# A two-block transformer kernel: one-pass mask products and alternating score banks in block one

### Which function is being tuned?

```python
z = jnp.einsum('bqhd,bkhd->bhqk', qblk, kf) * scale
mask = kpos[None, :] < qpos[:, None]
log_keep = jnp.where(mask, jax.nn.log_sigmoid(-z), 0.0)
after = lax.cumsum(log_keep, axis=3, reverse=True) - log_keep
a = jnp.where(mask, jnp.exp(jax.nn.log_sigmoid(z) + after), 0.0)
out = jnp.einsum('bhqk,bkhd->bqhd', a, vf)
```

### What does the change do?

Four edits, all in block one.

1. The mask constants and the identity get copies of the type `float32r`: `mask_r` lies on the masks' own place in `cst`, `ident_r` in an unused end of `mtmp`. DVE writes both at the start, PE waits once for `masks_ready`. All mask products use them. The masks' value is -2^100 in place of -1e30.
2. `z_scores` and `keep_sums` of unit u use the same two banks, 3 and 4 for even u and 5 and 6 for odd u. So `keep_sums(u)` waits for `sp_done` of its own unit ahead of its first matmul, which overwrites the scores, and `z_scores(u)` waits for `a_exp` of unit u-2.
3. In PE's loop `z_scores(u)` stands behind the piece and behind `high_pair`, ahead of `group_sum`.
4. ACT and DVE read the banks of the unit's parity.

```diff
@@ SBUF views
+        mask_r, ident_r = sb("mask_r", 53248 + C_CAUS, 2 * P, F32R), sb("ident_r", 56784 + 64, P, F32R)[:]
+        caus_r, prev_r = mask_r[:, 0:P], mask_r[:, P:2 * P]
@@ PE, start
             pe.wait_ge(consts_loaded, 32)
+            pe.wait_ge(masks_ready, 2)
@@ PE, scores
-                            pe.matmul(ps[3 + e][:, 0:P], ident, cst[:, C_PREV:C_PREV + P], start=False, stop=False)
-                        pe.matmul(ps[3 + e][:, w - P:w], ident, cst[:, C_CAUS:C_CAUS + P], start=False, stop=True).then_inc(sm["sc_ready"], 1)
+                            pe.matmul(ps[3 + e][:, 0:P], ident_r, prev_r, start=False, stop=False)
+                        pe.matmul(ps[3 + e][:, w - P:w], ident_r, caus_r, start=False, stop=True).then_inc(sm["sc_ready"], 1)
@@ PE, stick-breaking units
+        def z_banks(u):
+            first = 3 + 2 * (u % 2)
+            return ps[first:first + 2]
-                    for bank in banks:
-                        mm = pe.matmul(bank[:, 0:P], ident, cst[:, C_PREV:C_PREV + P], start=False, stop=stop)
+                    for bank in z_banks(u):
+                        mm = pe.matmul(bank[:, 0:P], ident_r, prev_r, start=False, stop=stop)
                 def z_scores(u):
-                    pe.wait_ge(*at("sp_done", u)) if u else pe.wait_ge(*at("p_exp", TN))
-                    masked_scores(u, ps[3:5], True).then_inc(sm["z_ready"], 1)
+                    if u >= 2:
+                        pe.wait_ge(*at("a_exp", u - 1))
+                    else:
+                        pe.wait_ge(*at(("p_exp", "pt_copied")[u], TN))
+                    masked_scores(u, True).then_inc(sm["z_ready"], 1)
                 def keep_sums(u):
-                    pe.wait_ge(*at("a_exp", u)) if u else pe.wait_ge(*at("pt_copied", TN))
-                    masked_scores(u, ps[5:7], False)
                     pe.wait_ge(*at("sp_done", u + 1))
-                    for e, bank in enumerate(ps[5:7]):
+                    masked_scores(u, False)
+                    for e, bank in enumerate(z_banks(u)):
                 for u in range(1, len(U) + 1):
-                    if u < len(U):
-                        z_scores(u)
                     if pieces:
                         piece()
...
                     elif u == 8:
                         high_pair(range(2, 4))
+                    if u < len(U):
+                        z_scores(u)
@@ ACT (DVE's softplus the same way)
-                        lz, z = lz_both(u, w), z_both(w)
+                        lz, z = lz_both(u, w), z_both(u, w)
-                        nc.scalar.activation(both(a_t, k), wz_both(T - k * P), ACT.Exp).then_inc(sm["a_exp"], 1)
+                        nc.scalar.activation(both(a_t, k), z_both(u - 1, T - k * P), ACT.Exp).then_inc(sm["a_exp"], 1)
@@ DVE, start
+            nc.vector.tensor_copy(ident_r, ident).then_inc(masks_ready, 1)
+            nc.vector.tensor_copy(mask_r[:], cst[:, C_CAUS:C_CAUS + 2 * P]).then_inc(masks_ready, 1)
```

More of the change, by code:

```diff
@@ L202, in build @@
         par_loaded = ctx.enter_context(nc.semaphore("par_loaded"))
+        masks_ready = ctx.enter_context(nc.semaphore("masks_ready"))
         consts_loaded = ctx.enter_context(nc.semaphore("consts_loaded"))
@@ L372, in both, with z_both @@
             return t[:, 0:2560].rearrange("p (e c) -> p e c", e=2)[:, :, OFF[k]:OFF[k] + T - k * P]
[L374 to L380, removed]
+        def z_banks(u):
+            first = 3 + 2 * (u % 2)
+            return ps[first:first + 2]
+        def z_both(u, w):
+            o = 1536 + 1024 * (u % 2)
+            return ps_t[:, o:o + 1024].rearrange("p (e c) -> p e c", e=2)[:, :, 0:w]
         def lz_both(u, w):
@@ L724, in _, with masked_scores @@
                 U = units()
-                def masked_scores(u, banks, stop):
+                def masked_scores(u, stop):
                     hp, k = U[u]
                     w = T - k * P
-                    for e, bank in enumerate(banks):
+                    for e, bank in enumerate(z_banks(u)):
                         r = slice(64 * e, 64 * e + 64)
                         pe.matmul(bank[:, 0:w], H[DK + hp][r, k * P:(k + 1) * P], H[DQ + hp][r, k * P:T], start=True, stop=False)
-                    for bank in banks:
-                        mm = pe.matmul(bank[:, 0:P], ident, cst[:, C_PREV:C_PREV + P], start=False, stop=stop)
+                    for bank in z_banks(u):
+                        mm = pe.matmul(bank[:, 0:P], ident_r, prev_r, start=False, stop=stop)
                     return mm
                 def z_scores(u):
-                    pe.wait_ge(*at("sp_done", u)) if u else pe.wait_ge(*at("p_exp", TN))
-                    masked_scores(u, ps[3:5], True).then_inc(sm["z_ready"], 1)
+                    if u >= 2:
[3 more added lines that the diff above has]
+                    masked_scores(u, True).then_inc(sm["z_ready"], 1)
                 def keep_sums(u):
                     hp, k = U[u]
-                    pe.wait_ge(*at("a_exp", u)) if u else pe.wait_ge(*at("pt_copied", TN))
-                    masked_scores(u, ps[5:7], False)
                     pe.wait_ge(*at("sp_done", u + 1))
-                    for e, bank in enumerate(ps[5:7]):
+                    masked_scores(u, False)
+                    for e, bank in enumerate(z_banks(u)):
                         for k2 in range(k, NT):
@@ L1845, in _ @@
                     dve.wait_ge(*at("z_ln", u + 1))
-                    nc.vector.scalar_tensor_tensor(both(sp_ts[hp], k), z_both(w), 0.0, lz_both(u, w),
+                    nc.vector.scalar_tensor_tensor(both(sp_ts[hp], k), z_both(u, w), 0.0, lz_both(u, w),
                                                    ALU.max, ALU.add).then_inc(sm["sp_done"], 1)
@@ L2356 @@
         c[64 + i, C_SWAP + 16 + i] = 1.0
-    c[:, C_CAUS:C_CAUS + P] = np.where(a[None, :] <= a[:, None], 0.0, -1e30)
-    c[:, C_PREV:C_PREV + P] = np.where(a[None, :] > a[:, None], 0.0, -1e30)
+    c[:, C_CAUS:C_CAUS + P] = np.where(a[None, :] <= a[:, None], 0.0, -2.0 ** 100)
+    c[:, C_PREV:C_PREV + P] = np.where(a[None, :] > a[:, None], 0.0, -2.0 ** 100)
     freq = (10000.0 ** (-np.arange(16, dtype=f4) / f4(16))).astype(f4)
```

### What did one profiled run look like?

How to read it: one execution, slowest core, us unless ns; L and a number is a source line. 1 busy time by engine, 2 the same in 40 slices (tenths; PEclk the granted TensorE clock), 3 DMA queues, 4 the chain that set the end, 5 groups by cost and what they waited for, 6 DMA issues and landing times.

```text
span 2468.3 us, 35168 instructions
## 1 busy us (share of the span) xinstructions
PE 2334.3 (95%) x12018; PEld 1821.8 (74%) x12018; DVE 1619.0 (66%) x2702; ACT 1016.0 (41%) x1662; POOL 705.9 (29%) x438
## 2 busy tenths in 40 slices
PE   8999889999878899989999999999999999999998
PEld 5767566776568689967766788888677667888886
DVE  7776578765587577546484576776565854776665
ACT  4344523345534466544262444442242524444421
POOL 3211033211143356632101333334221013333342
PEclk9999999999999999999999999999999999999999
DMA  5421224412144145543110234446422102344464
GB/s 209 168 73 62 76 103 153 166 45 69 60 158 128 64 143 184 174 151 112 69 52 1 94 136 153 144 143 238 170 104 77 52 1 94 136 143 138 145 232 143
DMA packets 81104, 293.98 MB, mean 119 GB/s; under 512 B 9009, under 2 KB 10450, under 8 KB 79028
## 3 DMA queue, kind: packets, MB, share of 16 engines
q1 hardware_dynamic: 80948, 292.03, 34.6%
HBM read 289.90 MB, written 2.10 MB: 118 GB/s over the span
## 4 chain that ended last, share of the span: by engine, by line
PE 52%; DVE 2%; issue 1%; ACT 1%; DVEq 0%; ACTq 0%
PE banks L1147 6%; PE banks L1149 6%; PE banks L1143 6%; PE banks L1172 3%; PE banks L1166 3%; PE banks L1165 3%; PE banks L874 3%; PE banks L875 3%; PE banks L879 3%; PE banks L1026 2%; PE banks L1045 2%; PE banks L1056 2%; PE banks L896 1%; PE banks L891 1%; PE banks L892 1%
## 5 line engine op out<-in xcount | busy, mean ns | idle before, releaser
L1472 ACT ACTIVATE wh_t<-ring 128x1024 fp32r<-128x1024 f32 x264 | 279.0, 1058 | 496.6 <-PE banks L1149 297.9
L1947 DVE TENSOR_TENSOR wl_t<-ring,wh_t 128x512 fp32r<-128x512 f32 x264 | 202.7, 769 | 286.5 <-ACT wh_t L1472 281.8
L2274 POOL TENSOR_TENSOR wl_t<-ring,wh_t 128x512 fp32r<-128x512 f32 x132 | 223.5, 1696 | 513.3 <-ACT wh_t L1472 491.9
L2312 POOL TENSOR_TENSOR wl_t<-ring,wh_t 128x512 fp32r<-128x512 f32 x132 | 236.5, 1792 | 419.9 <-ACT wh_t L1472 419.8
L2241 POOL TENSOR_TENSOR wl_t<-ring,wh_t 128x512 fp32r<-128x512 f32 x72 | 122.8, 1708 | 470.0 <-ACT wh_t L1230 454.1
L1149 PE MATMUL banks<-xl_t,wh_t 128*128 128x512 f32 (+1 forms) x960 | 203.0, 354 | 0.0
L1147 PE MATMUL banks<-xh_t,wl_t 128*128 128x512 f32 (+1 forms) x960 | 203.0, 354 | 0.0
L1143 PE MATMUL banks<-xh_t,wh_t 128*128 128x512 f32 (+1 forms) x960 | 203.0, 354 | 0.0
L1165 PE MATMUL banks<-gh_t,wh_t 128*128 128x512 f32 (+1 forms) x528 | 180.6, 354 | 1.0 <-ACT wh_t L1472 1.0
L1166 PE MATMUL banks<-gl_t,wh_t 128*128 128x512 f32 (+1 forms) x528 | 180.3, 354 | 0.0
L1149 PEld LDWEIGHTS banks<-xl_t,wh_t 128*128 128x128 f32 x960 | 161.4, 189 | 25.0
(11 more groups left out here) (376 smaller groups left out, 4658.2 us busy)
## 6 DMA issues: line engine op xcount, KB each, us to landing
ring<-w_d SPq DMA_DIRECT2D x338, 512.0 KB, 4.0
m_t<-wmod_d SPq DMA_DIRECT2D x160, 512.0 KB, 3.5
qh_t<-tables_d SPq DMA_DIRECT2D x6, 1024.0 KB, 4.7
m_t<-tables_d SPq DMA_DIRECT2D x6, 1024.0 KB, 7.0
par<-p_d SPq DMA_DIRECT2D x4, 696.0 KB, 5.5
x_t<-x_in_d SPq DMA_DIRECT2D x4, 512.0 KB, 7.1
big<-tables_d SPq DMA_DIRECT2D x2, 1024.0 KB
out_d<-x_t SPq DMA_DIRECT2D x4, 512.0 KB, 2.8
```

Source lines behind the costliest of these rows:

```text
L1472: nc.scalar.activation(WH[j % 2], slot2(j), ACT.Copy).then_inc(sm2["w2_hi"], 1)
L1947: nc.vector.tensor_tensor(WL[j % 2][:, 512:1024], slot2(j)[:, 512:1024], WH[j % 2][:, 512:1024].bitcast(F32), ALU.subtract).then_inc(sm2[" ...
L2274: pool.tensor_tensor(WL[j % 2][:, 0:512], slot2(j)[:, 0:512], WH[j % 2][:, 0:512].bitcast(F32), ALU.subtract).then_inc(sm2["w2_lo_a"], 1)
L2312: pool.tensor_tensor(WL[q % 2][:, 0:512], slot2(24 + q)[:, 0:512], WH[q % 2][:, 0:512].bitcast(F32), ALU.subtract).then_inc(sm2["w2_lo_a"], 1)
```

### What were the times without the change?

| | us |
|---|---|
| median of 3 runs | 2470.17 (2467.98 to 2470.34) |
| the profiled execution's own time | 2470.11 |
| its span on the core | 2468.3 |
| PE busy | 2334.3 (95%) |
| DVE, ACT, POOL busy | 1619.0, 1016.0, 705.9 |
| attention stage of layer 0 | 131.0 to 226.6 |
| stick-breaking stage of layer 0, to the last `keep_sums` | 226.6 to 313.3 |

### What happened to the run time?

Run time stayed within half a per cent, down by 0.47%.

| | us, median (lowest to highest, runs) | ratio to before, 95% interval |
|---|---|---|
| before | 2469.27 (2467.98 to 2470.43, 7) | |
| changed kernel | 2457.69 (2453.97 to 2462.58, 7) | 0.9953 (0.9943 to 0.9963) |
| its profiled execution | 2455.66, span 2453.9 | |

The change makes the kernel 11.6 us faster in these runs; 14.4 were forecast. A second set of runs gave 6.9 (experiment 7). The two profiled executions differ by 14.4 us in span (2468.3 and 2453.9). That this is the forecast number is luck: the changed kernel's executions lie 8.6 us apart and those of before 2.5, and the profiled one is among its faster ones.

The account below looks back on a forecast made before the run. TensorE was taken as the bound, busy 2334.3 of 2468.3 us. Terms -3.5 -1.1 -3.5 +1.6 -0.7 make -7.2 a layer, -14.4 in all: 2455.7 us from 2470.1, range 2449 to 2467.5.

Parts of the forecast that it names:

- A mask costs 0.11 us: Block one's 128-column mask products: one-pass takes 0.11 us where four-pass takes 0.22, saving 0.11 us a mask.
- Rival 1: The stream alone sets a mask product's time, 0.067 us; whole kernel 2451.1 us; chance 0.15.
- rival 2: One-pass masks at 128 columns still cost 0.22 us, so only the order gains; 2467.1 us; chance 0.12.
- Attention -3.5: Attention stage, 44 masks a layer: 4.8 us saved, less 0.9 and 0.4 lost to waits, keeps -3.5 us a layer.
- Up to `keep_sums(1)` -1.1: Start of the stick stage until `keep_sums(1)` ends: ten cheaper masks, no PE waits, -1.1 us a layer.
- `keep_sums(1)` to `keep_sums(3)` 22.5: Between these ends, 26.05 us becomes 22.5, -3.5 a layer: idle time and low clock go, a 1.5 us wait appears.
- rival 3: The wait at `group_sum(2)` swallows the order's gain at unit 4 while the +1.6 stays; 2462.7 us; chance 0.12.
- `keep_sums(3)` to `high_pair` +1.6, wait about 7: Unit 5's scores behind the piece delay ACT and DVE by 1.6 us a layer; the 5.46 us wait becomes about 7.
- Behind it -0.7: From PE's resuming with `high_pair`: same instructions reordered at low clock, only six masks gain, -0.7 us a layer.
- No gap at a change of form: Dense pieces start behind four-pass masks without a visible gap; a gap where one-pass and four-pass products alternate would prove rival 4.
- rival 4: Each change between one-pass and four-pass products costs 0.11 us, +13 us; 2480 us with masks at 0.22; chance 0.07.
- The sum -14.4: All terms over both layers of block one: -7.2 us a layer, -14.4 us in all, giving 2455.7 us.

Follow-up runs that it names:

- experiment 7: The changed kernel run once more, unaltered, to see its spread: 2461.33 us, ratio to before 0.9965.
- experiment 5: Changed kernel with ACT's last three gate sigmoids later, DVE's accumulator copy and weight remainder before the gates, unit 7's scores ahead of `high_pair`: 2446.01 us.
- experiment 3: Changed kernel with unit 5's scores put ahead of the dense piece again: 2455.73 us, ratio to before 0.9950.
- experiment 4: Changed kernel with DVE's copy of the last accumulator right behind unit 5's softplus and a weight remainder behind the gates: 2456.34 us, ratio to before 0.9951.
- experiment 2: Changed kernel with the old four-pass float32 masks, keeping the new banks and order: 2469.98 us, ratio to before 1.0002.
- experiment 1: Kernel before with the one-pass masks alone, banks and order left old: 2459.38 us, ratio to before 0.9966.

### Why was the prediction right, and where it was not?

- **A mask costs 0.11 us**: shown by the starts at 141.31, 141.42 and 141.53. Rival 1 (0.067) and rival 2 (0.22) are out. In the stick stage two masks took 0.55 us to the next start (271.46 to 272.01) and now take 0.28 (263.27 to 263.55), while the group of products behind them takes 0.05 more (4.53 against 4.48): 0.11 a mask again. The weight loads of the four masks start at 141.14, 141.25, 141.36 and 141.47, with records of 0.19, so they keep the same pace. That the load sets the pace, and not some other time that each product takes, fits but was not tested. The Trainium skill ("TensorE: Matmul & The Clock Gate", on LDWEIGHTS) has the load last the weight columns over 1.2 GHz, 107 ns; this trace agrees in the pace, 0.11 from load to load. The Trainium skill's figure for a load and product of 128 columns (same page, back-to-back issue gap, about 81 ns) is not reached here; the measured 0.11 decides.
- **Attention -3.5**: -4.0, from the same dense product to unit 0's scores. The wait for the output copy grew from 3.4 us (4 times) to 4.3 (5 times), the 0.9 that was taken off. The further 0.4 that I took off as an estimate was not lost: 4.8 less 0.9 is 3.9. All nine profiles with one-pass masks have 96.50 to 96.55 us for this stage in layer 0, the two with plain ones 100.46 and 100.47. No cost of DVE's two copies at the start of the program can be seen: the nine profiles with them reach the stage at 125.22 to 126.49 us, the two without at 126.13 and 126.32.
- **Up to `keep_sums(1)` -1.1**: -0.9. **`keep_sums(1)` to `keep_sums(3)` 22.5**: 22.63 in the profile, with the new wait at 1.48 (forecast 1.5). The stretch was right, the condition was not: the clock falls there in some executions (experiments 5 and 7) and then the group sum takes 1.4 us more. That is the mechanism of rival 3, PE's clock falling at the new wait; it takes 1.4 us of the 3.5 there and not the whole gain.
- **`keep_sums(3)` to `high_pair` +1.6, wait about 7**: +1.88 and 7.63, by the chain that was described (experiments 3 and 4).
- **Behind it -0.7**: -1.2 (19.40 us from PE's resuming to `stick_values(1)`, before 20.61). "Both at the low clock" did not hold: unit 7's scores ran at full clock (1.13 us, before 2.08), and in experiment 2 and in layer 1 of the changed kernel's second profile they did not.
- **No gap at a change of form**: the product behind four masks, of the other form, starts 0.59 us after the first of them, and a group of two masks with the products behind it gains the 0.22 us that it should; rival 4 is out, as the masks alone gain 10.0 us (experiment 1).
- **The sum -14.4**: -11.6 in one set of runs and -6.9 in another. The step that failed is the worth of the new order, -3.5 and +1.6 with the masks' share in them, which I set at about -1.5 a layer for the order itself. Measured alone it is worth 0 (experiment 2), on top of the masks nothing that the runs can tell (experiment 7), and the masks alone give 10.0 us (experiment 1), where the forecast had 11.4 for them. Between the ends of `keep_sums(1)` and `keep_sums(3)`, where I had -3.5, the kernel with the masks alone was already 2.1 shorter in layer 0 (23.99 us for 26.05), as its clock stayed up there, and the order gave 1.4 more; against that stand the 2.0 that the order costs ahead of `high_pair`. I priced the low clock behind unit 4's wait as something the order removes for good and took the clock of the other places as fixed. The runs show that it comes and goes: at full clock behind 3.02 us of wait in one layer of experiment 1, low behind 3.03 in the other; low for longer behind `high_pair`'s wait in 2; low or not behind the same 1.48. Both medians lie inside the forecast range, which was wide enough for rivals 2 and 3 as well; 2461.33 is nearer to rival 3's 2462.7 than to 2455.7.

What decides whether the clock falls in a given execution is open: the same instructions with the same waits showed either level. The spread is not explained by the new wait at the third group sum alone. It shrank from 8.6 and 9.3 us to 2.2 when that wait was taken away (5 runs), but the masks alone, which never had that wait, were 7.4 us apart (9 runs).

### What carries over to other kernels?

Price a stall by what feeds its releaser, not by its length: here one piece moved ahead of a unit's scores took away one wait and lengthened the next, since the scores started a chain over three engines. When an edit to an order gives nothing, look for the chain that caps it before undoing it: the same edit was worth nothing with that chain and 7 to 9 us without. A mask added by a product of 128 columns cost 0.11 us a record here, whether of one pass or of two, so what can be saved is the number of records.

### What was not expected of the hardware?

- The granted clock behind a wait was not settled by the wait's length: behind 1.48 us it was 1.00 or 0.56 (1.98 and 3.41 us for the same sum), behind 3.02 and 3.03 it was 1.00 and 0.50 (1.87 and 3.52 us for the same eight products). The mean granted clock of the changed kernel's executions ran from 0.984 to 0.990 and their times from 2464.25 to 2453.97 us, while the kernel before had 0.988 each time and stayed within 3.8 us in 18 runs.
- One-pass products of 128 columns among plain float32 ones showed no gap at the change of form: the float32 swap product at 141.74 starts 0.21 us after the last mask, 0.10 more than a mask's own 0.11; before the change it was the same 0.10 (0.32 behind the last two records).
